# Turning a unit's probabilities before, rather than after, the probability products of the finished group in each attention step

### What is the reference?

```python
logits = jnp.where(mask, q @ k.T * scale + bias, NEG_INF)
p = jnp.exp(logits - jnp.max(logits, axis=-1, keepdims=True))
p = p / jnp.sum(p, axis=-1, keepdims=True)        # one "unit": 128 queries x n keys
o = p @ v                                          # needs p with keys on the partitions
```

### What was edited?

In each step TensorE's block for the turn of unit s - look moves from behind the burst to ahead of it. Before, the order was logits, fills, burst, turn, fills; after, it is logits, fills, turn, burst, fills. No instruction is added or removed, the waits go with their instructions, and neither the other engines' lists nor the plan of the fills changes.

```diff
                     for j, m in spots.get(2 * s, []):
                         product(j, m)
+                    if 0 <= s - look < NU:
+                        u = units[s - look]
+                        pe.wait_ge(scaled, s - look + 1)
+                        for grp in u["groups"]:
+                            if grp["g"] >= 2:
+                                pe.wait_ge(ev_done, grp["g"] - 1)
+                            for x, (col, _) in enumerate(grp["tiles"]):
+                                ins = nc.tensor.transpose(PS[:, TP[grp["g"] % 2], x * P:(x + 1) * P], p_sb[:, col:col + P], ident)
+                            ins.then_inc(tr_done, 1)
                     for n in bursts_at.get(s, []):
                         b = bursts[n]
                         tr = tracks[b["k"]]
...
                         ins.then_inc(pv_done, 1)
-                    if 0 <= s - look < NU:
-                        u = units[s - look]
-                        pe.wait_ge(scaled, s - look + 1)
-                        for grp in u["groups"]:
-                            if grp["g"] >= 2:
-                                pe.wait_ge(ev_done, grp["g"] - 1)
-                            for x, (col, _) in enumerate(grp["tiles"]):
-                                ins = nc.tensor.transpose(PS[:, TP[grp["g"] % 2], x * P:(x + 1) * P], p_sb[:, col:col + P], ident)
-                            ins.then_inc(tr_done, 1)
                     for j, m in spots.get(2 * s + 1, []):
                         product(j, m)
```

### What does the profiler show before the change?

The page is one execution under the profiler, slowest core; times in us unless marked ns, Lnnn a source line. Parts: engine busy times, 40 slices in busy tenths (PEclk is TensorE's granted clock), DMA queues, the critical chain, the costliest instruction groups (busy, mean ns, idle before and its releaser), DMA issues. The chain is left out here.

```text
span 1664.6 us, 21416 instructions
## 1 busy us (share of the span) xinstructions
PE 1595.5 (96%) x7536; PEld 955.1 (57%) x7536; DVE 545.0 (33%) x1698; ACT 583.1 (35%) x1561; POOL 509.9 (31%) x490
## 2 busy tenths in 40 slices
PE   6899999999999999999999997999999999999998
PEld 5555455565555555544444495667667667667443
DVE  3352534443222222212222301144444344444122
ACT  4131444444333333311112121245555455455100
POOL 0002434444332322310000200246556555556000
PEclk9999999999999999999999998999999999999999
DMA  8512100100401010051110811310010010100421
GB/s 248 125 46 55 23 21 3 23 2 0 120 20 39 13 39 14 1 165 50 51 51 26 233 39 38 77 27 14 1 39 14 1 39 14 27 14 1 140 78 61
DMA packets 110434, 82.97 MB, mean 50 GB/s; under 512 B 51392, under 2 KB 99648, under 8 KB 109920
## 3 DMA queue, kind: packets, MB, share of 16 engines
q1 hardware_dynamic: 107776, 71.82, 15.7%
q0 software_dynamic: 2384, 9.08, 1.9%
q10 hardware_dynamic: 144, 0.49, 0.1%
HBM read 68.27 MB, written 11.01 MB: 48 GB/s over the span
## 5 line engine op out<-in xcount | busy, mean ns | idle before, releaser
L763 PE MATMUL PS<-hT,w_slots 128*128 128x512 f32 x864 | 407.1, 593 | 2.9 <-PEq L350 1.5
L998 POOL TENSOR_SCALAR work_odd<-work_odd 128x64 f32<-128x64 f32 (+8 forms) x224 | 260.3, 1175 | 202.3 <-DVE work_odd L1066 179.6
L998 POOL TENSOR_SCALAR work<-work 128x256 f32<-128x256 f32 (+7 forms) x160 | 195.8, 1226 | 344.9 <-DVE work L1063 344.9
L763 PEld LDWEIGHTS PS<-hT,w_slots 128*128 128x128 f32 x864 | 148.6, 191 | 110.1 <-issue 108.8
L959 ACT ACTIVATE work<-PS 128x256 f32<-128x256 f32 (+3 forms) x192 | 80.2, 432 | 254.7 <-PE PS L931 254.3
L1045 DVE CUSTOM_DVE_ANT_0 PS<-PS,work_odd 128x64 f32<-128x64 f32 (+4 forms) x192 | 105.3, 559 | 193.4 <-PE PS L903 183.6
L1147 PE MATMUL PS<-work,oT 128*128 128x512 f32 x384 | 167.7, 597 | 0.7 <-PEq L830 0.7
L959 ACT ACTIVATE work_odd<-PS 128x384 f32<-128x384 f32 (+3 forms) x228 | 99.6, 461 | 176.1 <-PE PS L931 175.4
L903 PE MATMUL PS<-keys,queries 128*128 128x512 f32 (+4 forms) x512 | 136.6, 390 | 0.5 <-ACT work_odd L968 0.5
L968 ACT ACTIVATE work_odd<-PS,work_odd 128x64 f32<-128x64 f32 (+8 forms) x224 | 123.6, 556 | 32.1 <-DVE work_odd L1045 29.5
L1147 PEld LDWEIGHTS PS<-work,oT 128*128 128x128 f32 x384 | 73.0, 192 | 90.5 <-issue 90.5
(11 more groups left out here) (231 smaller groups left out, 2017.2 us busy)
## 6 DMA issues: line engine op xcount, KB each, us to landing
w_slots<-w_mem_kv SPq DMA_DIRECT2D x16, 512.0 KB, 4.2
w_slots<-w_in_odd SPq DMA_DIRECT2D x13, 512.0 KB, 3.9
work<-x SPq DMA_DIRECT2D x8, 512.0 KB, 8.8
w_slots<-w_in_even SPq DMA_DIRECT2D x8, 512.0 KB, 4.0
w_slots<-w_in_even SPq DMA_DIRECT2D x16, 256.0 KB, 3.9
work<-w_out_even SPq DMA_DIRECT2D x8, 512.0 KB, 6.3
work_odd<-x SPq DMA_DIRECT2D x8, 512.0 KB, 4.6
x_scratch<-work_odd SPq DMA_DIRECT2D x8, 512.0 KB, 2.9
```

Source lines behind the costliest of these rows:

```text
L763: return nc.tensor.matmul(PS[:, bank, :], w[:, m, :], hT[:, m, cut], start=m == 0, stop=m == KT - 1)
L998: ins = nc.gpsimd.tensor_scalar(cut, cut, coef[:, p["col"]:p["col"] + 1], None, ALU.mult)
```

### How long did it take before?

| | before |
|---|---|
| time, median of 3 runs | 1663.97 us (1663.64 to 1664.21) |
| profiled execution: its own time | 1666.71 us |
| profiled execution: span, mean granted clock | 1664.6 us, 0.988 |
| TensorE busy (matmul) | 1595.5 us, 96% |
| ScalarE busy | 583.1 us, 35% |
| VectorE busy | 545.0 us, 33% |
| GpSimd busy | 509.9 us, 31% |

### What did the forecast say?

The prediction took TensorE to bound the kernel where the change acts. It summed 1664.0 - 5.5 (copy waits) + 4 (scaling waits) = 1662.5 us, 8 in 10 between 1656 and 1670.

### Did it help?

New time over old: 1.003, so close to no change.

The changed kernel is slower: the ratio of its time to that of the kernel before is 1.003 (95% interval 1.0017 to 1.0044), with medians of 1668.85 us against 1666.78 us over the runs of this comparison. One of the twelve runs of the changed kernel took 3442.85 us; it is in that median, but counts as slow and is in no ratio or mean here. On a second occasion, beside other runs of the kernel before, the ratio was 1.0041 (1.0028 to 1.0054), 1671.95 us against 1665.78 us. By the means the distance is 4.3 us (1669.6 against 1665.3) on the first occasion and 5.2 us (1670.8 against 1665.6) on the second. So the change costs about 5 us, 0.3 to 0.4%.

The account below looks back on a forecast made before the run.

Parts of the forecast that it names:

- What bounds the kernel, and that only TensorE's idle time can move: TensorE, busy 96% of the span, gets the same instructions in another order; only its idle time in the attention stages can move.
- The burst's wait for the copy shrinks by 5 to 6 us: Bursts wait 9.3 us for ScalarE's copy of the group turned last; turning first was to take away 5 to 6 us.
- The turn waits 3 to 5 us longer for the scaling: The turn, a burst earlier against GpSimd's scaling, was to lengthen some seven waits by half a burst: 3 to 5 us added.
- The rival that I had named: Scaling hidden by the burst shows about 1 us in some 15 steps, giving 1673.5 us; slower had chance 0.28.
- the order itself: TensorE was taken to run the same instructions in another order; the sum gave this no term.
- Earlier turns let ScalarE start earlier, under 1 us: Earlier turns were to let ScalarE start copies and exponentials earlier, worth under 1 us.

### Why was the prediction wrong?

I had forecast no clear change, 1.5 us faster if anything; the kernel became about 5 us slower (ratio 1.003, interval 1.0017 to 1.0044, and 1.0041 on a second occasion). The time lies inside the stated range of 1656 to 1670 us, but on the other side of the kernel before. That it lies inside is no merit of the sum: the range was 14 us wide, and the sum came out on the wrong side.

**Main cause.** Turning first does take away the waits that it can take away, 8.0 us, and gives more than that back in two places: the turn waits 5.4 us longer for GpSimd's scaling, and the instruction behind each burst of 64-column products becomes a dearer one, about 5.6 us over 122 bursts. By these terms the kernel is 3.0 us slower, and 2.9 us is what the timed runs show when they are compared at equal clock. Each of the two was then taken away alone. With GpSimd's scaling cut to half of the columns, the changed order took 1659.4 us (ratio 0.9954 to 0.998) and the old order 1661.6 us (0.9966 to 0.9985), so that there it was not the slower one; at equal clock the cut took 7.5 us from the new order and 4.1 us from the old one. With one tile of the turn kept behind each burst, so that a turn and not a fill follows it, the kernel took 1668.5 us where the changed one took 1672.0 us. At equal clock that is 1.2 us less (standard error 0.3), where the terms of its trace gave 3.0 us: the dearer follower is shown in the trace, and its full price in the time is not.

**What bounds the kernel, and that only TensorE's idle time can move: right in its first half.** TensorE is busy for 96% of the span before and after. Besides the places where the clock fell, what moved is what it does or waits for in the attention stages. That only its idle time can move was wrong: its busy time grew by 6.5 us, and here the sum lost a term (below).

**"The burst's wait for the copy shrinks by 5 to 6 us": too small.** It fell from 9.3 to 1.3 us, by 8.0 us. I had reasoned that a turn of two groups must itself wait for the same copy and so covers only half of it. The trace shows 1.0 us of such waits at the turn after, against 1.4 us before: half a turn, some 0.4 us, was enough.

**"The turn waits 3 to 5 us longer for the scaling": right mechanism, slightly small.** It waits 8.5 us instead of 3.1 us, in 13 places instead of 7; the waits became more, rather than the same ones longer (0.65 us instead of 0.44 us on average). In most steps the scaling has ended a burst's length before the old place of the turn; in 11 steps of the sparse stage it has not, which hold 6.0 us, and in two at the end of the sliding-window stage, which hold 2.5 us. The rival that I had named, some 15 more steps of about 1 us each, was of this kind and too dear: there are six more waits and 5.4 us more in all. The waits at the ends of the stages are matched by the burst waits that go there, though: with the new order only in the last steps the ratio was 1.0005 (0.9996 to 1.0014), and with the new order everywhere else 1.0024 (1.0013 to 1.0036). The loss lies in the body of the stages.

**The step that failed: the sum had no term for the order itself.** I took the same instructions in another order to take the same time. They do not. I put this term at nothing, and it measured 5.6 us by counting the pairs, 5.3 us when each matmul is compared with itself in the other trace. A fill right behind a turn reaches the next matmul in 0.432 us, and right behind a burst of products with 64-column weights in 0.534 us; a turned tile in the same place takes 0.165 us instead of 0.109 us. Leaving the burst costs 0.102 us before a fill and 0.056 us before a turn. The old order had a turn there 127 times of 128, the new one 5 times. In the profile this stands as 8 ns more in the mean of a fill (L763), 601 instead of 593 ns: here the changed kernel, and then the one with a tile kept behind the burst, whose mean is that of the kernel before (407.1 us, 593 ns).

```profile
L763 PE MATMUL PS<-hT,w_slots 128*128 128x512 f32 x864 | 413.5, 601 | 2.8 <-PEq L350 1.5 <-PEq L830 0.7 <-DVE queries L1784 0.6
```
```profile
L763 PE MATMUL PS<-hT,w_slots 128*128 128x512 f32 x864 | 407.1, 593 | 2.9 <-PEq L350 1.5 <-PEq L830 0.7 <-DVE queries L1789 0.7
```

The Trainium skill, TensorEngine Tiling (Array Packing), Key Properties, says that changing the tiling mode drains TensorE. By that rule going from 64-column products to full-width ones costs time in either order. The trace agrees that leaving the burst costs something, and adds that the price depends on what follows: twice as much before a 512-column fill as before a 128-column turn.

**"Earlier turns let ScalarE start earlier, under 1 us": right, 0.5 us.** TensorE's logits wait 3.1 us instead of 3.6 us for the even layer's exponentials; the half microsecond went at the end of the sliding-window stage (0.9 to 0.4 us). Elsewhere ScalarE was idle for two thirds of the time anyway. Its idle time before the odd layer's copies fell from 176.1 to 137.7 us, while that before its exponentials rose from 32.1 to 60.0 us.

**The clock: partly open.** The terms come to 3.0 us, and the measured difference is about 5 us. At the same mean granted clock, 0.988, the timed runs of the changed kernel average 1669.2 us (3 runs) and those of the kernel before 1666.3 us (13 runs): 3 us, which is the sum of the terms. One line through all runs of all kernels gives 2.9 us at equal clock (standard error 0.3). The rest goes with the clock, which is lower in the changed kernel's runs (mean 0.987 over 17 runs, down to 0.983) than in those before (0.989 over 40 runs, never under 0.987). With the scaling halved, the changed order had 0.990. So the lower clock goes with the longer waits for the scaling, but with the new order at the ends of the stages alone the clock was also 0.987, and the time was that of before (1.3 us less at equal clock). Where these falls lie in the slower runs no trace shows; that they are caused by the waits, or by the order at all, is a guess.

### What carries over to other kernels?

When work is reordered on the bound engine, price the pairs of neighbours and not only the waits: take from the trace the time from one start to the next for each kind of instruction behind each other kind, and count how often each pair occurs in either order. If it costs no wait, keep something small (a transpose) behind a burst of narrow-column products rather than a wide matmul: here the mean of a fill went back to 593 ns, but later copies took 2.6 us of it back in waits. And a turn moved ahead of work that needs nothing is a wait moved ahead of it as well: look for the places where no filler stands between, the ends of the stages, before moving it.

### What did the runs show of the hardware that was not expected?

- Leaving a run of products with 64-column weights costs 0.056 us before a 128-column transpose and 0.102 us before a 512-column matmul with 128-column weights (0.534 us instead of 0.432 us). For logits it is 0.021 us with 64 columns (0.133 instead of 0.112 us, 12 places) and 0.052 us with 256 columns (0.271 instead of 0.219 us, 4 places). Changing the follower in 122 places adds up to 5.3 us of 1665 us in the trace. Behind the bursts with 128-column weights (the memory heads) the fill takes 0.432 us, the same as behind a turn, so it is leaving the 64-column products and not the burst as such that costs.
- The granted clock of one and the same kernel differs between runs in where it is at 1.2 GHz, and the time is 0.94 us longer for each 0.001 by which the mean is lower (104 runs): both traces of the changed kernel have a stretch of it behind the sparse stage, one of them also at 255 and 723 us, where the other has none. Their spans are 1667.9 and 1663.6 us, with 40.8 and 30.3 us at the lower level.
